# A two-layer decoder trunk on one core: the order of the high and low weight products in the matmul units

**Profile.** One profiled execution on the slowest core, in us unless ns is written; L12 is line 12 of the kernel. 1 busy time (PEld: TensorE's weight loads), 2 busy tenths in 40 slices (PEclk: granted clock), 3 DMA queues, 4 the chain that ended last, 5 costly groups with the idle time before them and its releaser, 6 DMA issues. The chain is left out here.

```text
span 2665.7 us, 46463 instructions
## 1 busy us (share of the span) xinstructions
PE 2625.5 (98%) x15411; PEld 2292.3 (86%) x15411; DVE 1788.8 (67%) x2612; ACT 1429.2 (54%) x2210; POOL 196.4 (7%) x179
## 2 busy tenths in 40 slices
PE   7999999999999999999999999999999999999999
PEld 6888888888888888888888888888888888888888
DVE  7677777765677777775555756665677777775444
ACT  5676766654455555554444545555455555554443
POOL 0111111121200000000111000001300000000000
PEclk9999999999999999999999999999999999999999
DMA  5655555556555555556666565322555555556665
GB/s 185 218 191 194 191 191 185 193 171 189 180 184 188 188 187 187 188 187 188 189 187 195 175 197 191 103 95 93 183 181 189 189 189 188 189 188 183 188 188 168
DMA packets 135254, 481.94 MB, mean 181 GB/s; under 512 B 15104, under 2 KB 17152, under 8 KB 134160
## 3 DMA queue, kind: packets, MB, share of 16 engines
q1 hardware_dynamic: 132480, 467.72, 55.6%
q0 software_dynamic: 2336, 12.65, 1.4%
q10 hardware_dynamic: 368, 0.65, 0.1%
HBM read 478.80 MB, written 2.16 MB: 180 GB/s over the span
## 5 line engine op out<-in xcount | busy, mean ns | idle before, releaser
L969 DVE TENSOR_TENSOR w_lo<-raw,w_hi 128x1024 fp32r<-128x1024 f32 x900 | 1102.1, 1225 | 720.9 <-ACT w_hi L350 719.8
L682 PE MATMUL ps<-xn,w_hi 128*128 128x512 f32 x4768 | 1509.1, 398 | 17.3 <-DVE xn L995 10.7
L350 ACT ACTIVATE w_hi<-raw 128x1024 fp32r<-128x1024 f32 x900 | 938.7, 1044 | 889.5 <-PE ps L684 870.7
L684 PEld LDWEIGHTS ps<-xn,w_lo 128*128 128x128 f32 x4768 | 896.9, 188 | 212.2
L684 PE MATMUL ps<-xn,w_lo 128*128 128x256 f32 x4768 | 938.2, 278 | 0.0
L682 PEld LDWEIGHTS ps<-xn,w_hi 128*128 128x128 f32 x4768 | 728.4, 189 | 26.0 <-DVE xn L995 11.3
L682 PE MATMUL ps<-hid,w_hi 128*128 128x512 f32 x1408 | 446.9, 395 | 0.0
L684 PEld LDWEIGHTS ps<-hid,w_lo 128*128 128x128 f32 x1408 | 264.6, 188 | 57.1
L684 PE MATMUL ps<-hid,w_lo 128*128 128x256 f32 x1408 | 288.0, 279 | 0.0
L682 PEld LDWEIGHTS ps<-hid,w_hi 128*128 128x128 f32 x1408 | 219.6, 189 | 5.5
L682 PE MATMUL ps<-y_ssm,w_hi 128*128 128x512 f32 x512 | 161.6, 397 | 0.0
(11 more groups left out here) (238 smaller groups left out, 1762.9 us busy)
## 6 DMA issues: line engine op xcount, KB each, us to landing
raw<-w_gu SPq DMA_DIRECT2D x352, 512.0 KB, 3.8
raw<-w_ssm_in SPq DMA_DIRECT2D x162, 512.0 KB, 3.6
raw<-w_down SPq DMA_DIRECT2D x128, 448.0 KB, 3.4
raw<-w_nsa_in SPq DMA_DIRECT2D x82, 512.0 KB, 3.6
raw<-w_ssm_out SPq DMA_DIRECT2D x64, 512.0 KB, 4.5
raw<-w_down SPq DMA_DIRECT2D x64, 512.0 KB, 3.6
raw<-w_nsa_out SPq DMA_DIRECT2D x32, 512.0 KB, 4.0
wcum<-cum_scratch POOLq DMA_DIRECT2D x8, 1024.0 KB, 7.3
```

The lines of the kernel that those rows point to most:

```text
L350: act.activation(w_hi[:, slot, 0:n * P], raw[:, slot, 0:n * P], ACT.Copy).then_inc(unit_rounded, 1)
L682: pe.matmul(acc[:, 0:2 * n], w_hi[:, slot, cols], x[:, kb, 0:2 * n], start=(kb == 0), stop=False)
L684: mm = pe.matmul(acc[:, n:2 * n], w_lo[:, slot, cols], x[:, kb, 0:n], start=False, stop=(kb == p.blocks - 1))
L969: TT(w_lo[:, slot, 0:n * P], raw[:, slot, 0:n * P], w_hi[:, slot, 0:n * P].bitcast(F32), ALU.subtract).then_inc(unit_split, 1)
```

**Old kernel.**

- median of 3 runs: 2668.93 us (2667.43 to 2669.12)
- profiled execution: its own time, its span: 2667.43 us, 2665.7 us
- granted TensorE clock, mean: 0.996
- PE busy: 2625.5 us (98%), 15411 matmuls
- PEld (weight loads, overlap PE): 2292.3 us (86%), 15411 loads
- DVE, ACT, POOL busy: 1788.8 (67%), 1429.2 (54%), 196.4 (7%) us
- DMA: 481.94 MB, mean 181 GB/s
- blocks through `gemm_unit` (L682 and L684, each): 4768 of xn, 1408 of hid, 512 of y_ssm, 256 of o_nsa: 6,944

**Task.**

```python
z, xbc, dt = _split(h @ w_in, [SSM_D_INNER, SSM_CONV_DIM, SSM_N_HEADS])      # 2048 -> 10304
...
return y.astype(h.dtype) @ w_out                                            # 4096 -> 2048
...
q, kc, vc, ks, vs, kw, vw, gates = _split(h @ w_in, ...)                     # 2048 -> 5168
...
return out @ w_out                                                          # 2048 -> 2048
...
def conv_ffn(h, w_gu, conv_w, conv_b, w_down):
    gate, up = _split(h @ w_gu, [FFN_HIDDEN, FFN_HIDDEN])                    # 2048 -> 2 x 5632
    return (jax.nn.silu(causal_dwconv(gate, conv_w, conv_b)) * up) @ w_down  # 5632 -> 2048
```

**Change tried.** In `gemm_unit` the blocks of a unit are taken one at a time instead of in pairs. For each block the 256-column product of `w_lo` comes first and the 512-column product of `w_hi` after it; only for the first block of a tile does the high product come first, since it is the one that starts the bank. The `stop` mark and the addition to `unit_used` are then on the last high product instead of the last low one. The numbers of matmuls, weight loads and columns stay.

```diff
-                slots = [(k0 + b, slice(b * P, (b + 1) * P)) for b in range(p.sizes[v])]
                 pe.wait_ge(unit_split, p.unit0 + v + 1 + i * p.body)
-                for at in range(0, len(slots), 2):
-                    pair = slots[at:at + 2]
-                    for kb, cols in pair:
-                        pe.matmul(acc[:, 0:2 * n], w_hi[:, slot, cols], x[:, kb, 0:2 * n], start=(kb == 0), stop=False)
-                    for kb, cols in pair:
-                        mm = pe.matmul(acc[:, n:2 * n], w_lo[:, slot, cols], x[:, kb, 0:n], start=False, stop=(kb == p.blocks - 1))
+                for b in range(p.sizes[v]):
+                    kb = k0 + b
+                    hi, lo = w_hi[:, slot, b * P:(b + 1) * P], w_lo[:, slot, b * P:(b + 1) * P]
+                    if kb:
+                        pe.matmul(acc[:, n:2 * n], lo, x[:, kb, 0:n], start=False, stop=False)
+                    mm = pe.matmul(acc[:, 0:2 * n], hi, x[:, kb, 0:2 * n], start=(kb == 0), stop=(kb == p.blocks - 1))
+                    if kb == 0:
+                        mm = pe.matmul(acc[:, n:2 * n], lo, x[:, kb, 0:n], start=False, stop=False)
                 mm.then_inc(unit_used, 1)
```

**Effect.** Slower: a run takes 0.81% more time than it did.

The changed kernel takes 2687.48 us as the median of 4 runs (2686.01 to 2694.59), the kernel before 2668.18 us (median of 4, 2664.42 to 2669.12). The ratio is 1.0081, 95% interval 1.0066 to 1.0095: slower, by about 19 us.

What follows compares the result with a forecast made beforehand. TensorE's matmul-to-matmul step was taken to bound the kernel. Overhead by matmul gave 29 us less (2640 us), by column 51 us more (2720 us); with neither firm, no change was forecast: 2668 us, range 2642 to 2698 us.

Steps and rivals of the forecast that it cites:

- what bounds the kernel: Whole kernel: TensorE sets the time, busy 98% of the span, with no waits in a steady stretch; matmul-to-matmul steps count.
- the counts: Gate-up and down blocks: no matmul, weight load or column removed; half the loads stay under short matmuls, so none becomes exposed.
- the carrying over from the compression stage: Compression stage's 256-column steps, 118.2 ns each, 11.5 above ideal, used to price the new order: 343 or 355 ns a block.
- The reading by the column: Overhead goes by column, 0.462 ns each: 355 ns a block, 51 us more, 2720 us; slower overall had chance 0.30.
- the price of a block before: Old order, one wide and one narrow matmul: 347 ns, 27 ns above the 320 ns ideal at 2.4 GHz.

**Why the prediction was wrong.**

The forecast was no change at 2668 us. The kernel came out 0.81% slower (2687.48 against 2668.18 us, interval 0.66 to 0.95%). The median lay within the range of 2642 to 2698 us, but the loss is clear of the noise and came by a way that the forecast did not have.

**Main cause.** With lengths alternating 256, 512, 256, 512 columns TensorE's steps fall into one of two repeating patterns, 346.7 or 353.3 ns for a block (one 512 and one 256 column product, each with its own weights). The old order 512, 512, 256, 256 runs at 348.3 ns (349.1 in the down stages, whose units of 7 blocks end in a single pair). The changed kernel breaks the alternation once in a tile, at its first block, where the high product has to come before the low one; in the gate-up stages (16 blocks a tile) every such break, from the fourth tile on, leaves the blocks behind it in the slow pattern, 352.8 to 352.9 ns on the mean, and their 2,816 blocks pay 12.2 of the 19 us. In the down stages (44 blocks a tile) the break meets the slow pattern at another place and the fast one follows, so that tiles of 353.1 and 346.7 ns a block take turns, and they lose 0.5 us each. The rest is in the projections of the SSM and attention parts, from 350.3 to 351.8 ns a block where it was 348.3 to 348.5.

That the break decides is shown, not argued. With the break taken out (high before low in every block) gate-up went to 346.7 ns a block and the kernel to 2664.75 us, a ratio of 0.9988. With one swap of two neighbours put into each tile of that kernel, inside the tile and not across its border, gate-up went to 352.8 ns and the kernel to 2691.10 us, 1.0079. With the break at each unit of 7 or 8 blocks, so twice as often in gate-up, the units there alternate between the two patterns, 349.6 ns on the mean, and the kernel took 2677.89 us, 1.0040 of before: more breaks, and less loss.

**Right: what bounds the kernel.** TensorE was busy for 98% of the span before and after, no new wait came up, and DVE and ACT work stayed; the time was to be sought in the step from matmul to matmul, and it was there.

**Right, but it proves less than it was taken for: the counts.** Matmuls, weight loads and columns stayed the same, and in both orders half of the loads run under a short matmul. The step from there, that no load becomes exposed and so only the overhead per matmul or per column counts, treated the overhead as a sum over single matmuls. It isn't one. The step after a 512-column product took from 224 to 241 ns and that after a 256-column one from 112 to 120 ns, with the same operands' shapes, depending on the sequence it stood in.

**Wrong: the carrying over from the compression stage.** Its steps of 118.2 ns were for 256 columns after 256 columns. They were read in two ways, as 11.5 ns a matmul (343 ns a block, 29 us less) and as 0.462 ns a column (355 ns, 51 us more), and the two were taken to lie on both sides of nothing. The measured blocks are 346.7 and 353.3 ns: neither reading fits either of them, and nothing held the kernel at the middle of the two. A sequence of equal lengths says little about one of mixed lengths. The reading by the column came near the gate-up stages' 352.8 ns, but by no right of its own, since the very same lengths, without the break, ran at 346.7.

**A small misreading: the price of a block before.** It was taken as 347 ns, from the number of matmuls in a window of 100 us. From start to start it is 348.3 ns, and 349.1 in the down stages. This moves both readings by about 9 us towards faster and leaves the forecast as it was.

**Missed: the exception for the first block.** The forecast treated the change as an even swap of one order for another and never looked at the one place per tile where the new order is broken. It costs nothing where it stands (695 ns for its two blocks, 347.5 ns each, no more than in the old order), and yet it decided the result.

The Trainium skill, "TensorE: Matmul & The Clock Gate", section "Back-to-back issue gap", says that in a stream of weight loads and matmuls the spacing is set by both, and gives for one isolated matmul of N columns N/2.4 + 2.5 ns. From that formula a 512-column and a 256-column product, each by itself, are an estimated 325 ns (215.8 + 109.2). In the streams here no order reaches that: the cheapest block is 346.7 ns at a granted clock of 1.00, and the order moves it by 2%. How much of a step the weight loads set, no run here shows.

What stays open is the mechanism inside the engine. Which activations neighbouring products read plays no part: with the low product taken from a block four places on, the times stayed (gate-up 346.7 ns, the kernel 2664.35 us, ratio 0.9985). The weight loads weren't tried by themselves. That the place of a break in the pattern decides what follows is read from the traces of three kernels, and no run moved a break by one step alone.

**What to carry to other kernels.**

When a stage is bound by back-to-back matmuls with a weight load each, the price of a step belongs to the sequence, breaks included: read the starts over some tens of matmuls in each stage, look for the repeating pattern, and price an order only from a stretch with the same mixture of lengths. An irregular place that costs nothing itself (a first block in another order) can move all the blocks behind it, so take it out, or put one in, before concluding on the order. Where a gain or loss of 1% differs between stages that run the same inner loop, compare block by block and stage by stage, not by the whole.

**What the hardware showed that was not expected.**

- A strictly alternating stream of 512 and 256 columns stays in one pattern for hundreds of blocks: with high before low in every block it kept to 346.7 ns a block through a gate-up stage of 1,408 blocks (490 us, the waits of its first tiles included). After an interruption by other matmuls it can come up in the slow one: the attention's output projection ran at 353.0 ns a block in the same kernel. Ten runs of it ranged from 2658.51 to 2679.65 us; that this comes from the pattern picked after interruptions is likely, but only one of them has a trace.
- A break of the alternation does not by itself make the stream slow. In the slow pattern (117, 241, 120, 236, 113, 233 ns) a break behind the 120 ns step was followed by the slow pattern again in 505 of 506 places, and one behind the 113 ns step by the fast one in 418 of 419. These are counts from the traces of the three kernels with breaks (the changed one, the one with a break at each unit, the one with the swap). So the same break cost 4.5 ns a block with 16 blocks a tile and 0.8 ns with 44.
- The overhead above the columns was there at the high clock and not at the low one. The first blocks of the kernel before ran at a granted clock of 0.50 (1.2 GHz), and there two blocks, 27.61 to 28.89 us, took 1.28 us: 640 ns a block, which is 768 columns at 1.2 GHz and nothing more. At 2.4 GHz two blocks of the same order take 0.697 us, 57 ns above the 0.640 of their columns. The window (the granted clock is the 0.50 behind the busy times) and the two starts:

```profile
27.60:28.90 1.30, 1.30 (x6) 1.11 (x6) 1.30 (x4) 1.05 (x1) 0.00 (x0) 0.50 0.00 0
```

```profile
27.61 1.05 PE L682 MATMUL ps<-xn,w_hi 128*128 128x512 f32 x2
...
28.89 0.69 PE L682 MATMUL ps<-xn,w_hi 128*128 128x512 f32 x2
```
